# Sums of squares of query and key blocks: squares split in two fp32r parts, four single-pass matmuls with ones instead of two fp32 ones

## The chip, the cores and the metric

The kernel is one program on one core of a Trainium2 chip. The metric is device time in microseconds (us), the median of several executions. Profiles are of one execution each. The engines are PE (TensorE), DVE (VectorE), ACT (ScalarE), POOL (GpSimd) and SP (SyncE, which here only starts DMAs); each has its own in-order stream of instructions, and they wait for each other by semaphores.

## What is computed

One inference step of a two-layer decoder on 512 prompt tokens and 8 x 4 sample tokens. What matters here is the projection of the queries and the shared keys, and the norm over each head's 128 channels:

```python
def rms_norm(x, g):
    xf = x.astype(jnp.float32)
    y = xf * lax.rsqrt(jnp.mean(xf * xf, axis=-1, keepdims=True) + EPS)
    return (y * g.astype(jnp.float32)).astype(x.dtype)

def shared_kv(x, pos, norm_kv, w_kv, k_norm):
    kv = rms_norm(x, norm_kv) @ w_kv
    k, v = jnp.split(kv, [QK_DIM], axis=-1)
    k = rope(rms_norm(k.reshape(B, T, N_HEADS, 2, HEAD_DIM), k_norm), pos)

def diff_query(x, pos, norm_g, w_in, q_norm):
    h = rms_norm(x, norm_g) @ w_in
    q, z = jnp.split(h, [QK_DIM], axis=-1)
    q = rope(rms_norm(q.reshape(B, T, N_HEADS, 2, HEAD_DIM), q_norm), pos)
```

Before it stands a layer with a short convolution, after it the attention of prompt and samples and the output projection.

## The kernel before

The kernel has three stages: the convolution layer (`seven_products`), the projection to queries, gates, keys and values together with the scores of the samples against the cached keys (`project_and_score`), and attention with the output projection (`attend_and_project`). The change lies in the second, from about 950 to 1940 us.

**Blocks and steps.** The second stage makes 64 blocks of 128 output channels for 544 tokens (`T`, two groups of `GT` = 272), in the order `KINDS = "qzkv"`: 16 query blocks (0 to 15), 16 gate blocks (16 to 31), 16 key blocks (32 to 47), 16 value blocks. The loop `for n in range(N)` runs on each engine. In step n PE multiplies block n in fp32r, a 32-bit format that it reads in a single pass: 64 matmuls with the rounded weight (`hi_part`, L1728), in two halves, then 32 with its remainder (`lo_part`, L1736), in two halves. A plain fp32 matmul is shown as two records in the trace and as one instruction in the program.

**The norm of a block.** The rest of block n - 1 is done in step n. When its last matmul is done DVE takes it out of PSUM (`evacuate`, L1631); ACT squares it (`square`, L1538, into `r`, a part of the tile `work`); PE adds the squares over the 128 partitions by two fp32 matmuls with a matrix of ones (`sum_squares`, L1744), which stand between `hi_part` and `lo_part`; ACT makes 1/sqrt of the sums (`norm_scale`, Ln at L112 and Exp at L116, with a table load before each). DVE's `finish`, which scales, rotates and copies (L1652 to L1659), comes one step later still: in step n it treats block n - 2 and fills `h_tile`. ACT stores the tile to DRAM (`keep`, L1509), and for key blocks PE transposes it (`turn_tile`, L1758) between the halves of `lo_part`.

**Other work in the streams.** On ACT each step also holds the rounding of the next block's weight (`split_hi`, L1503), behind the square; every even step ends with the scaling of the next two blocks' raw weights (`scale_pair`, 16 instructions, L1491), and some with the laying out of queries (L1556) or the moving of scores (L1569). DVE makes the weight's remainder (`split_lo`, L1620), behind `finish`. From step 18 on both share in the scores of the cached keys, which are cut in units: DVE transposes a unit (two instructions of L1670), PE multiplies it (`score`, L1779). A step has two to four units, named A to D by their place: A's transposes stand right behind `evacuate` on DVE, those of B, C and D behind `split_lo`; on PE A is multiplied behind `hi_part`, C at the step's end, D amid the next step's `hi_part`. Two buffers hold transposed units.

**Semaphores.** In the first stage `gate_step` counts three operations (`GATES = 3`) in each of eight rounds and `cg_scaled` one more.

## Time and profile before

| | us |
|---|---|
| median of 3 runs | 2448.53 |
| lowest, highest | 2445.89, 2450.52 |
| the profiled execution | 2448.32 |
| its span, first to last instruction | 2446.5 |

| engine | busy us, share of the span |
|---|---|
| PE | 2340.5 (96%) |
| DVE | 1683.8 (69%) |
| ACT | 1240.0 (51%) |
| POOL | 106.2 (4%) |

The mean granted clock of TensorE is 0.987 of full speed. The second stage divides into query blocks (to about 1180 us), gate blocks (to 1402), key blocks (to 1672) and value blocks (to 1939). The chain that ended last has 82% of its length on PE. A timeline row gives the start, the length, the engine, the line and the tiles of an instruction, and in brackets how long the engine was idle before it and for what.

### The profile page before, as it was taken

How to read it: one execution, taken by the hardware profiler on the slowest of the kernel's cores; microseconds unless marked ns; L12 is line 12 of the kernel's file. 1: busy time of each engine (PE TensorE's matmuls, PEld its weight loads, DVE VectorE, ACT ScalarE, POOL GpSimd, SP SyncE). 2: the span in 40 equal slices, each digit the busy share in tenths (PEclk: the TensorE clock that was granted, in tenths of full speed). 3: DMA queues.
4: the chain of work that ended last, by engine and by line, in shares of the span. 5: the costliest groups of instructions: out<-in, count | busy, mean ns of one | idle time of the engine just before them, and what ended most of it. 6: DMA issues, size and time to landing. Idle time of an engine off the chain costs nothing.

```text
span 2446.5 us, 49394 instructions
## 1 busy us (share of the span) xinstructions
PE 2340.5 (96%) x20006; PEld 2039.7 (83%) x20006; DVE 1683.8 (69%) x1984; ACT 1240.0 (51%) x2236; POOL 106.2 (4%) x69
## 2 busy tenths in 40 slices
PE   5999999999998995999999999999999989899998
PEld 3999999999998995999999998999999733355555
DVE  6888788888886881545789887877667667633311
ACT  5544444444443443777555578777555445521111
POOL 3000000000000111000000000000000022300000
PEclk9999999999999997999999999999999999999999
DMA  5343444344358665334477787877889899999998
GB/s 194 89 131 104 136 132 131 105 124 132 101 170 298 200 210 201 103 109 156 159 263 265 257 291 259 281 279 255 284 313 312 300 380 422 385 362 380 390 407 300
DMA packets 383750, 573.24 MB, mean 234 GB/s; under 512 B 19577, under 2 KB 304754, under 8 KB 364274
## 3 DMA queue, kind: packets, MB, share of 16 engines
q1 hardware_dynamic: 305858, 461.55, 54.6%
q10 hardware_dynamic: 77536, 108.26, 12.3%
q8 instruction: 158, 2.59, 0.4%
q14 instruction: 70, 0.57, 0.1%
q0 software_dynamic: 128, 0.26, 0.0%
HBM read 509.36 MB, written 60.65 MB: 233 GB/s over the span
## 4 chain that ended last, share of the span: by engine, by line
PE 82%; DVE 6%; DMA 5%; ACT 4%; issue 2%; SPq 0%; ACTq 0%; POOL 0%; DVEq 0%
PE psum L1076 21%; PE psum L1728 18%; PE psum L1080 11%; PE psum L1736 9%; PE psum L2434 8%; PE psum L1779 4%; PE psum L2513 4%; DMA left<-in_w_out_a_dram 2%; DMA w_raw<-in_w_in_b_dram 2%; DVE h_keys_turned L1670 1%; PE psum L2492 1%; PE psum L1744 1%; PE psum L2473 1%; DMA w_raw<-in_w_kv_dram 1%; ACT w_raw L1491 1%
## 5 line engine op out<-in xcount | busy, mean ns | idle before, releaser
L1728 PE MATMUL psum<-x_hi,w_hi 128*128 128x272 f32 x2048 | 434.9, 293 | 23.6 <-ACT w_hi L683 23.6
L1728 PE MATMUL psum<-x_lo,w_hi 128*128 128x272 f32 x2048 | 426.2, 289 | 0.0
L452 ACT ACTIVATE left_rounded<-left 128x1024 fp32r<-128x1024 f32 x280 | 295.2, 1056 | 190.7 <-PE psum L1080 173.4
L1076 PE MATMUL psum<-right_a_rounded,left_rounded 128*128 128x272 f32 x2560 | 352.5, 290 | 7.8 <-DVE right_a_rounded L771 3.2
L763 DVE TENSOR_TENSOR left_rounded<-left,left_rounded 128x1024 fp32r<-128x1024 f32 x280 | 342.1, 1224 | 21.8 <-ACT left_rounded L452 21.2
L1728 PEld LDWEIGHTS psum<-x_hi,w_hi 128*128 128x128 f32 x2048 | 322.5, 190 | 40.6 <-ACT w_hi L683 23.9
L1076 PEld LDWEIGHTS psum<-right_a_rounded,left_rounded 128*128 128x128 f32 x2560 | 335.4, 190 | 8.9 <-issue 8.9
L1728 PEld LDWEIGHTS psum<-x_lo,w_hi 128*128 128x128 f32 x2048 | 322.3, 189 | 0.0
L1670 DVE STREAM_TRANSPOSE h_keys_turned<-h_ring 128x1024 f32<-128x1024 f32 x256 | 299.9, 1215 | 19.2 <-PE psum L1779 9.7
L1736 PE MATMUL psum<-x_hi,w_lo 128*128 128x272 f32 x2048 | 284.1, 294 | 0.0
L1076 PE MATMUL psum<-right_b_rounded,left_rounded 128*128 128x272 f32 x1920 | 265.6, 291 | 8.2 <-DVE work L790 6.8
L1736 PEld LDWEIGHTS psum<-x_hi,w_lo 128*128 128x128 f32 x2048 | 264.1, 188 | 8.4 <-issue 4.9
L1076 PEld LDWEIGHTS psum<-right_b_rounded,left_rounded 128*128 128x128 f32 x1920 | 252.0, 190 | 9.3 <-ACT left_rounded L452 8.1
L1491 ACT ACTIVATE w_raw<-w_raw,params 128x256 f32<-128x256 f32 x496 | 201.6, 495 | 85.2 <-DMA w_raw<-in_w_kv_dram 64.4
L1620 DVE TENSOR_TENSOR w_lo<-w_raw,w_hi 128x2048 fp32r<-128x2048 f32 x63 | 143.8, 2282 | 77.1 <-ACT w_hi L1503 77.1
L1080 PE MATMUL psum<-right_a_rounded,left_rounded 128*128 128x272 f32 x1280 | 185.9, 287 | 0.7 <-DVE left_rounded L763 0.7
L1080 PEld LDWEIGHTS psum<-right_a_rounded,left_rounded 128*128 128x128 f32 x1280 | 169.9, 188 | 1.0 <-DVE left_rounded L763 1.0
L1080 PE MATMUL psum<-right_b_rounded,left_rounded 128*128 128x272 f32 x960 | 140.3, 288 | 1.6 <-DVE left_rounded L763 1.6
L1779 PE MATMUL psum<-h_keys_turned,h_q_blocks 128*16 128x128 f32 x4096 | 136.5, 274 | 4.4 <-DVE h_keys_turned L1670 4.3
L2513 PE MATMUL psum<-ring,work 128*8 128x512 f32 x1024 | 136.3, 605 | 3.8 <-issue 3.8
L1503 ACT ACTIVATE w_hi<-w_raw 128x2048 fp32r<-128x2048 f32 x63 | 119.9, 1903 | 26.7 <-PE psum L1736 24.2
L1080 PEld LDWEIGHTS psum<-right_b_rounded,left_rounded 128*128 128x128 f32 x960 | 128.3, 189 | 1.8 <-DVE left_rounded L763 1.8
(251 smaller groups left out, 2729.6 us busy)
## 6 DMA issues: line engine op xcount, KB each, us to landing
h_ring<-in_cache_k_dram SPq DMA_DIRECT2D x256, 512.0 KB, 6.3
ring<-in_cache_v_dram SPq DMA_DIRECT2D x128, 1024.0 KB, 8.4
left<-in_w_in_a_dram SPq DMA_DIRECT2D x128, 512.0 KB, 4.0
w_raw<-in_w_kv_dram SPq DMA_DIRECT2D x16, 2048.0 KB, 12.8
w_raw<-in_w_in_b_dram SPq DMA_DIRECT2D x15, 2048.0 KB, 9.4
left<-in_w_out_a_dram SPq DMA_DIRECT2D x32, 512.0 KB, 5.7
wo_raw<-in_w_out_b_dram SPq DMA_DIRECT2D x32, 512.0 KB, 8.7
ring<-in_w_out_b_dram SPq DMA_DIRECT2D x16, 1024.0 KB, 6.5
```

What stands on the lines that cost most here:

```text
L452: act.activation(arena.left_high(q), arena.left(LEFT[mm], n), ACT.Copy).then_inc(hi_ready, 1)
L763: dve.tensor_tensor(arena.left_low(name, n), arena.left(name, n), arena.left_high(q).bitcast(F32), ALU.subtract).then_inc(lo_ready, 1)
L1076: pe.matmul(to, wh[:, k * P:(k + 1) * P], arena.right(RIGHT[mm], low)[:, k * GT:(k + 1) * GT], start=(mm in OPENS and k == 0 and low == 0) ...
L1080: last = pe.matmul(to, wl[:, k * P:(k + 1) * P], arena.right(RIGHT[mm], 0)[:, k * GT:(k + 1) * GT], start=False, stop=(k == EDGE - 1), ski ...
L1491: ins = act.activation(wk, wk, ACT.Copy, scale=m.PAR[:, gain + k:gain + k + 1])
L1620: dve.tensor_tensor(columns(m.PAIR_LO, n), src, tiles(m.WH[n % 2][:, :].bitcast(F32)), ALU.subtract).then_inc(lo_ready, 1)
L1670: dve.transpose(kth[u % 2][:, pair * 2 * QUAD:(pair + 1) * 2 * QUAD].rearrange("p (s x) -> p s x", s=2), ring[:, n % NRING * HALF:(n % NRI ...
L1728: pe.matmul(psum[n % 2][:, g, 0:GT], m.WH[n % 2][:, k * P:(k + 1) * P], x[:, k * T + g * GT:k * T + (g + 1) * GT], start=(k == 0 and x is ...
L1736: last = pe.matmul(psum[n % 2][:, g, 0:GT], w[:, k, :], m.XH[:, k * T + g * GT:k * T + (g + 1) * GT], start=False, stop=(k == KT - 1), ski ...
L1779: last = pe.matmul(bank[a * TURN:a * TURN + QN, u // 2 % 2, :, u % 2, :], qblk[half % 2][:, ch * QN:(ch + 1) * QN], keys[:, :, a * 4 + c, ...
L2434: last = pe.matmul(m.PS[:, A + b, :], w, (yh, yl)[x][:, (at_k + k) * SEQ:(at_k + k + 1) * SEQ], start=(at_k + k == 0 and not low and x == ...
L2513: last = pe.matmul(m.PS[c * B:c * B + 2 * NEW, OUT, :], wt[i % 2][:, weights_at(p, c):weights_at(p, c) + 2 * NEW], ring[v % NR][:, c * 512 ...
```

## The change

The square is split into a part rounded to fp32r and the remainder, and four fp32r matmuls with ones take the place of two fp32 ones.

- ACT: behind each square a Copy writes it, rounded, to `sq_high`. That memory is the block's own `h_tile` slot seen as fp32r, so the Copy also waits until the tile of two blocks ago has been stored (`scratch_out`) and transposed (`turned`).
- DVE: `split_square(n - 1)` subtracts the rounded part from the square into `sq_low`, which is the memory of the square itself, seen as fp32r. It stands behind the transposes of unit A and ahead of `finish(n - 2)`.
- PE: `sum_squares` waits for DVE's subtraction (`sq_split`), not for ACT's square, and has four matmuls.
- A rounded matrix of ones is made once, on DVE.
- In the first stage one semaphore is given up: `cg_scaled` becomes a fourth count of `gate_step`. The same instructions stand in the same order.

The diff, cut to its core (the rest renumbers the waits on `gate_step` and creates `sq_split`):

```diff
     m.ONES = sb("ones", [P, P])
+    m.ONES_ROUNDED = sb("ones_rounded", [P, P], F32R)
...
-GATES = 3
+GATES = 4
...
-        cg_scaled, us_step, u_ready = sem("cg_scaled"), sem("us_step"), sem("u_ready")
+        us_step, u_ready = sem("us_step"), sem("u_ready")
...
             pool.wait_ge(gate_step, GATES * EDGE)
-            pool.wait_ge(cg_scaled, EDGE)
...
                 if part == 3 and mm == 1:
-                    act.wait_ge(gate_step, GATES * i + 1)
+                    act.wait_ge(gate_step, GATES * i + 2)
...
-                    scaled(cg, rs2).then_inc(cg_scaled, 1)
+                    scaled(cg, rs2).then_inc(gate_step, 1)
...
-        tile = [sb(f"tile{s}", [P, T]) for s in range(2)]
+        with nc.sbuf_tensor("h_tile_rounded", [P, 2 * T], F32R) as tile_rounded:
+            pass
+        both_tiles = sb("tile", [P, 2 * T])
+        tile, sq_high = ([t[:, s * T:(s + 1) * T] for s in range(2)] for t in (both_tiles, tile_rounded))
+        sq_low = [m.WORK_ROUNDED[:, (2 + s) * T:(3 + s) * T] for s in range(2)]
...
                 if normed(n):
                     act.activation(r[s][:, :], plain[s][:, :], ACT.Square).then_inc(sq_ready, 1)
+                    act.wait_ge(sq_ready, 2 * norms_before(n) + 1)
+                    after(act, scratch_out[s], 16 * kept_in_slot(n))
+                    after(act, turned, turns_before(n - 1))
+                    act.activation(sq_high[s], r[s][:, :], ACT.Copy).then_inc(sq_ready, 1)
...
+            def split_square(n):
+
+                if normed(n):
+                    s = n % 2
+                    dve.wait_ge(sq_ready, 2 * norms_before(n) + 2)
+                    dve.tensor_tensor(sq_low[s], r[s][:, :], sq_high[s].bitcast(F32), ALU.subtract).then_inc(sq_split, 1)
+
...
             dve.wait_ge(tables_in, 32)
+            dve.tensor_copy(m.ONES_ROUNDED[:, :], m.ONES[:, :])
             split_lo(1)
...
                 if "A" in units:
                     turn_unit(units["A"])
+                if n >= 1:
+                    split_square(n - 1)
                 if n >= 2:
                     finish(n - 2)
...
             def sum_squares(n):
                 if normed(n):
-                    pe.wait_ge(sq_ready, norms_before(n) + 1)
-                    for g in range(G):
-                        last = pe.matmul(psum[n % 2][:, g, 0:GT], m.ONES[:, :], r[n % 2][:, g * GT:(g + 1) * GT],
-                                         start=True, stop=True)
+                    pe.wait_ge(sq_split, norms_before(n) + 1)
+                    for part in (sq_high[n % 2], sq_low[n % 2]):
+                        for g in range(G):
+                            last = pe.matmul(psum[n % 2][:, g, 0:GT], m.ONES_ROUNDED[:, :], part[:, g * GT:(g + 1) * GT],
+                                             start=(part is sq_high[n % 2]), stop=(part is sq_low[n % 2]), skip_group_check=True)
                     last.then_inc(summed, 1)
```

On DVE, step 41 of the program before (block 40 is evacuated, block 39 finished, block 42's weight split; L1670 are transposes of cached keys, L1681 one of scores):

```order
L1631 TENSOR_TENSOR work<-psum,rs 128x544
L1670 STREAM_TRANSPOSE h_keys_turned<-h_ring 128x1024 x2
L1652 SCALAR_TENSOR_TENSOR h_tile<-work,params 128x544
L1655 STREAM_SHUFFLE work<-h_tile 32x544
L1656 TENSOR_TENSOR work<-work 32x544
L1657 TENSOR_TENSOR h_tile<-h_tile,work 32x544
L1658 TENSOR_TENSOR h_tile<-h_tile,work 32x544
L1659 COPY k_sample<-h_tile 128x32
L1620 TENSOR_TENSOR w_lo<-w_raw,w_hi 128x16x128
L1670 STREAM_TRANSPOSE h_keys_turned<-h_ring 128x1024 x2
L1681 STREAM_TRANSPOSE h_scores_turned<-psum 128x512
```

And the same step of the changed kernel:

```order
L1639 TENSOR_TENSOR work<-psum,rs 128x544
L1685 STREAM_TRANSPOSE h_keys_turned<-h_ring 128x1024 x2
L1646 TENSOR_TENSOR work_rounded<-work,h_tile_rounded 128x544
L1667 SCALAR_TENSOR_TENSOR h_tile<-work,params 128x544
L1670 STREAM_SHUFFLE work<-h_tile 32x544
L1671 TENSOR_TENSOR work<-work 32x544
L1672 TENSOR_TENSOR h_tile<-h_tile,work 32x544
L1673 TENSOR_TENSOR h_tile<-h_tile,work 32x544
L1674 COPY k_sample<-h_tile 128x32
L1628 TENSOR_TENSOR w_lo<-w_raw,w_hi 128x16x128
L1685 STREAM_TRANSPOSE h_keys_turned<-h_ring 128x1024 x2
L1696 STREAM_TRANSPOSE h_scores_turned<-psum 128x512
```

The subtraction L1646 has come ahead of `finish` (now L1667 to L1674), of the weight's remainder (L1628) and of the next unit's transposes (L1685).

On ACT, from the end of step 40 to step 41, before (scores are moved and stored, a pair of weights scaled, block 40 squared, block 42's weight rounded):

```order
L1569 ACTIVATE h_scores_half<-h_scores_turned 32x32x4 x16
L1575 DMA score_scratch<-h_scores_half 128x512
L1491 ACTIVATE w_raw<-w_raw,params 128x256 x16
L1538 ACTIVATE work<-work 128x544
L1503 ACTIVATE w_hi<-w_raw 128x2048
```

And in the changed kernel:

```order
L1577 ACTIVATE h_scores_half<-h_scores_turned 32x32x4 x16
L1583 DMA score_scratch<-h_scores_half 128x512
L1495 ACTIVATE w_raw<-w_raw,params 128x256 x16
L1542 ACTIVATE work<-work 128x544
L1546 ACTIVATE h_tile_rounded<-work 128x544
L1507 ACTIVATE w_hi<-w_raw 128x2048
```

The Copy L1546 stands between the square (now L1542) and the weight's rounding.

On PE, step 41 from the score of unit A to the second half of `lo_part`, before:

```order
L1779 MATMUL psum<-h_keys_turned,h_q_blocks 16x4x32 x16
L1744 MATMUL psum<-work,ones 128x272 x2
L1736 MATMUL psum<-x_hi,w_lo 128x272 x16
L1758 MATMUL psum<-ident,h_tile 128x128 x4
L1761 MATMUL psum<-ident,h_tile 16x128 x2
```

And in the changed kernel:

```order
L1798 MATMUL psum<-h_keys_turned,h_q_blocks 16x4x32 x16
L1763 MATMUL psum<-h_tile_rounded,ones_rounded 128x272 x2
L1763 MATMUL psum<-work_rounded,ones_rounded 128x272 x2
L1754 MATMUL psum<-x_hi,w_lo 128x272 x16
L1777 MATMUL psum<-ident,h_tile 128x128 x4
L1780 MATMUL psum<-ident,h_tile 16x128 x2
```

One fp32 row of two has become two fp32r rows of two, at the same place.

## Rows read from the trace of the kernel before

**Rows 1.** Stretches (us): busy us (count) by engine, granted clock, DMA share, GB/s.

```profile
960.00:1180.00 220.00, 220.00 (x1690) 217.14 (x1689) 109.34 (x144) 159.85 (x238) 0.00 (x0) 0.99 0.38 124
...
1474.00:1720.00 246.00, 244.22 (x2812) 226.90 (x2811) 195.96 (x221) 184.64 (x384) 2.58 (x7) 1.00 0.79 271
```

**Rows 2.** Waits of PE, 950 to 1900 us: total us, times, longest.

```profile
PE psum L1779 <- DVE h_keys_turned L1670: 3.7, 4, 1.6
```

**Rows 3.** Groups by line on PE: count | busy us, mean ns | idle before.

```profile
L1736 PE MATMUL psum<-x_hi,w_lo 128*128 128x272 f32 x2048 | 284.1, 294 | 0.0
...
L1744 PE MATMUL psum<-work,ones 128*128 128x272 f32 x128 | 36.2, 405 | 0.0
```

**Rows 4.** Timeline of DVE, evacuations at block ends: start us, us, what [idle before].

```profile
1164.55 0.72 DVE L1631 TENSOR_TENSOR work<-psum,rs 128x544 f32<-128x544 f32 x1 [3.21 <-PE psum L1736]
...
1177.53 0.72 DVE L1631 TENSOR_TENSOR work<-psum,rs 128x544 f32<-128x544 f32 x1 [5.94 <-PE psum L1736]
...
1189.58 0.72 DVE L1631 TENSOR_TENSOR work<-psum,rs 128x544 f32<-128x544 f32 x1 [2.29 <-PE psum L1736]
```

**Rows 5.** Timeline of a query block's odd step, all engines.

```profile
1022.49 0.78 DVE L1652 SCALAR_TENSOR_TENSOR h_tile<-work,params 128x544 f32<-128x544 f32 x1
...
1026.48 0.18 DVE L1659 COPY q_sample<-h_tile 128x32 f32<-128x32 f32 x1
...
1026.84 0.64 ACT L1538 ACTIVATE work<-work 128x544 f32<-128x544 f32 x1
...
1029.31 2.29 DVE L1620 TENSOR_TENSOR w_lo<-w_raw,w_hi 128x2048 fp32r<-128x2048 f32 x1 [2.65 <-ACT w_hi L1503]
...
1029.70 1.08 PE L1744 MATMUL psum<-work,ones 128*128 128x272 f32 x4
```

**Rows 6.** Timeline of step 41, a key block's odd step, all engines.

```profile
1554.89 1.25 DVE L1670 STREAM_TRANSPOSE h_keys_turned<-h_ring 128x1024 f32<-128x1024 f32 x1 [1.03 <-DMA h_ring<-in_cache_k_dram]
...
1555.01 6.51 ACT L1491 ACTIVATE w_raw<-w_raw,params 128x256 f32<-128x256 f32 x16 [0.43 <-ACT h_scores_half L1569]
...
1556.05 0.74 DVE L1652 SCALAR_TENSOR_TENSOR h_tile<-work,params 128x544 f32<-128x544 f32 x1
...
1560.03 0.18 DVE L1659 COPY k_sample<-h_tile 128x32 f32<-128x32 f32 x1
...
1561.42 0.64 ACT L1538 ACTIVATE work<-work 128x544 f32<-128x544 f32 x1
...
1562.91 1.19 PE L1744 MATMUL psum<-work,ones 128*128 128x272 f32 x4
...
1563.89 2.29 DVE L1620 TENSOR_TENSOR w_lo<-w_raw,w_hi 128x2048 fp32r<-128x2048 f32 x1 [3.68 <-ACT w_hi L1503]
...
1565.95 0.60 PE L1758 MATMUL psum<-ident,h_tile 128*128 128x128 f32 x4
...
1566.10 2.36 DVE L1670 STREAM_TRANSPOSE h_keys_turned<-h_ring 128x1024 f32<-128x1024 f32 x2
```

**Rows 7.** Timelines of PE and ACT in steps 41, 33, 39, 47.

```profile
1568.70 1.07 PE L1779 MATMUL psum<-h_keys_turned,h_q_blocks 128*16 128x128 f32 x32
...
1422.17 0.64 ACT L1538 ACTIVATE work<-work 128x544 f32<-128x544 f32 x1
...
1425.01 1.18 PE L1744 MATMUL psum<-work,ones 128*128 128x272 f32 x4
...
1525.28 0.64 ACT L1538 ACTIVATE work<-work 128x544 f32<-128x544 f32 x1
...
1528.45 1.19 PE L1744 MATMUL psum<-work,ones 128*128 128x272 f32 x4
...
1662.38 0.64 ACT L1538 ACTIVATE work<-work 128x544 f32<-128x544 f32 x1
...
1663.87 1.18 PE L1744 MATMUL psum<-work,ones 128*128 128x272 f32 x4
```

**Rows 8.** DMA issues, 1474 to 1720 us: count, KB each, median us to landing.

```profile
k_scratch<-h_tile ACTq DMA_DIRECT2D x14, 256.0 KB, 3.2
```

More of the change, by code:

```diff
@@ L815, in make_u @@
                 h4, c4 = halves(b1), halves(cg)
-                dve.wait_ge(cg_scaled, i + 1)
+                dve.wait_ge(gate_step, GATES * i + 1)
                 dve.tensor_tensor(up[:, :, 2:2 + SEQ].rearrange("p b (g t) -> p b g t", g=G), h4[:, :, :, 0:GP], c4[:, :, :, 0:GP],
@@ L850, in make_y @@
             def make_y(i):
-                dve.wait_ge(gate_step, GATES * i + 3)
+                dve.wait_ge(gate_step, GATES * i + 4)
                 dve.tensor_tensor(b2, b2, cg, ALU.mult).then_inc(y_ready, 1)
@@ L857, in last_y @@
                 row, col = where
-                dve.wait_ge(gate_step, GATES * i + 3)
+                dve.wait_ge(gate_step, GATES * i + 4)
                 if n:
@@ L930, in conv_extras @@
                     if mm == 3:
-                        dve.wait_ge(gate_step, GATES * i + 2)
+                        dve.wait_ge(gate_step, GATES * i + 3)
                         scaled(cg, rs).then_inc(gate_step, 1)
@@ L1366, in project_and_score @@
         block_done, evacuated = sem("block_done"), sem("evacuated")
-        sq_ready, summed, r_step, tile_ready = sem("sq_ready"), sem("summed"), sem("r_step"), sem("tile_ready")
+        sq_ready, sq_split, summed, r_step, tile_ready = sem("sq_ready"), sem("sq_split"), sem("summed"), sem("r_step"), sem("tile_ready")
         turned, rows_ready, granted, dve_step = sem("turned"), sem("rows_ready"), m.granted, sem("dve_step")
```

## The prediction

> **What bounds the kernel now.** I read the busy times by stretch first, then who waits for whom, then single steps of the timeline. In the stretch of the query blocks PE is busy all the time, in that of the key blocks for 244.2 of 246.0 us [rows 1]. Between 950 and 1900 us PE waits 3.7 us in all for DVE's transposes of cached keys, at most 1.6 at once [rows 2]. So this stage lasts as long as PE has work, and work taken off PE is time gained, as long as ACT and DVE still hand over in time. DVE is busy 196 and ACT 185 of the 246 us of the key blocks [rows 1]: both have room on average. The question is whether they have it at the places where the change puts something.
>
> **What PE saves.** The fp32 sums are 128 records and 36.2 us busy, 1.13 us for each of 32 blocks [rows 3]; but ends of matmuls are modelled, and neighbours overlap. A better price is from whole steps. The evacuations at the block ends of two neighbouring steps are 12.98 us apart (1164.55 to 1177.53) where a sum is in the step, and 12.05 us in the next (1177.53 to 1189.58), a gate block's, which has none and is otherwise the same [rows 4]. So the sum costs 0.93 us. The 12.05 us are 96 fp32r matmuls of the same shape, 0.1255 each, and each of them has its own weight load, as the new ones have. Four cost 0.50 us. The gain is 0.42 us a step (0.58 from the busy times: 1.13 less four of 284.1/2048, 0.139, in rows 3), and 32 x 0.42 = 13.4 us, at most 18.6.
>
> A row shows 0.1255 us from one 272-column matmul to the next [rows 4]. The Trainium skill (TensorE: Matmul & The Clock Gate, Back-to-back issue gap) gives columns/2.4 + 2.5 ns, here 116 ns; an estimate from that page makes four of them 0.46 us and the whole gain 14.9 us. The trace's spacing is wider, and the sum goes by the trace.
>
> **What ACT and DVE get.** The trace has no such Copy; the square before it, of the same 128 x 544 elements, takes 0.64 [rows 5], and I take 0.65 (the 128 x 2048 rounding would give a quarter of about 1.9, 0.5). The subtraction is a 128 x 544 pass on DVE; the evacuation of that size takes 0.72 and the scaling 0.78 [rows 4, 5], and I take 0.72. That is 21 us more on ACT and 23 on DVE, beside PE's work where there is room. What costs is the order. `split_square` stands ahead of `finish`, `split_lo` and the transposes of units C and D on DVE, and waits for ACT. Until now DVE did `finish` while ACT was late; now it stands still until the square and its Copy are there, and everything behind comes that much later. ACT is late in the odd steps, because the even step ends with `scale_pair`, 6.5 us [rows 6].
>
> **Query blocks.** In the odd step ACT squares at 1026.84 and PE comes to the sum at 1029.70 [rows 5]. Square 0.64, Copy 0.65, subtraction 0.72 and some 0.1 for the hand-overs end at 1028.95: 0.7 us are left, so PE does not wait. That margin holds when all comes earlier, since ACT's row of work starts from PE's previous sum. `finish` was done from 1022.49 to 1026.66 and now follows at 1028.95: 4.15 us to 1033.1, then the weight's remainder (2.2) to 1035.3. The next evacuation, due about 1034.4, comes 0.9 us late; PE needs that half of PSUM only one block later, and the even step's square has no `scale_pair` ahead of it. The gain stays whole, 16 x 0.42 = 6.7 us. If Copy and subtraction took 0.7 more together, nothing would be lost yet.
>
> **Key blocks, step 41 in full.** [rows 6, 7] Unit A is transposed by 1556.1. ACT moved scores and scaled weights until 1561.42, and then squared; PE was at the sum at 1562.91. DVE did `finish` from 1556.05 to 1560.2, idled 3.68 us for the rounded weight, split it from 1563.89 to 1566.1 and had unit C transposed at 1568.46; PE wanted C at 1568.70. In the new order: square and Copy from 1561.42 to 1562.7, subtraction to 1563.5, `finish` (4.15) to 1567.7, remainder (2.2) to 1569.9, C (2.3) to 1572.2. From the start of the square to C's end that is 10.7 us with hand-overs, against 7.0 before. PE would come to C 5.79 us after the start of its sum (1562.91 to 1568.70), now 5.37. So PE's wait in an odd step of the key blocks is
>
> wait = (start of square - start of sum) + 10.7 - 5.37 = (start of square - start of sum) + 5.3.
>
> Here it is -1.49 + 5.3 = 3.8 us. It falls in three pieces: at the sum (square + 2.1 is 1563.5: 0.6), at `turn_tile`, which needs `finish` (1567.7 against 1565.95 less 0.42 plus 0.6: 1.5), and at C (the remaining 1.7). Nothing gives it back: PE was never idle, so what it starts late ends late.
>
> **All steps of the key blocks.** The lateness of the square, start of square less start of sum, is -2.84 in step 33 (the first of eight), -3.17 in step 39 and -1.49 in step 47 (the last) [rows 7]; the other odd ones are -4.88 (35), -7.8 (37), -2.58 (43) and -3.21 (45). By the formula PE waits 2.5 in step 33, 0.4 in 35, nothing in 37, 2.1 in 39, 3.8 in 41, 2.7 in 43, 2.1 in 45 and 3.8 in 47. In step 35 I take 1.7 for 0.4: ACT there waits for the weights, whose DMA SP starts only behind pages that wait for DVE's transposes of step 33, and those are now late. Even steps have the square early, 5.6 us and more ahead of the sum, and wait for nothing; step 36 is an exception, where PE waits 1.6 already [rows 2] because DVE is late, and the subtraction and ACT's Copy make it 1.2 more. The sum is 2.5 + 1.7 + 1.2 + 0 + 2.1 + 3.8 + 2.7 + 2.1 + 3.8 = 19.9 us. The gain of 16 x 0.42 is already taken off on the other side, so the key blocks come out at 19.9 - 6.7 = 13.2 us longer.
>
> **What costs nothing.** The Copy also waits for the store of the tile of two blocks ago; such stores land 3.2 us after their issue by the median [rows 8], and where the square is early (4.4 us behind the issue of the store, in step 39 to 40) another 6 us pass before PE needs the sum. The making of the rounded ones, one DVE pass of about 0.2 us, lies where DVE waits for ACT before the first block. The renumbered `gate_step` counts the same operations in the same order and PE's row there is untouched: 0, with a bound of a few tenths of a us either way over eight rounds.
>
> **The sum.** 2448.3 (the profiled execution; the median is 0.2 higher) - 13.4 + 19.9 = 2454.8 us.
>
> **The rivals.**
>
> *The whole gain.* If DVE's waits in `split_square` hid beside other waits, as the 3.68 us in step 41 suggest at first sight, PE would only lose its fp32 passes: 2448.3 - 13.4 = 2434.9, with the busy-time price 2429.7. For it: PE is the bound and DVE is idle 50 of 246 us in the key blocks. Against it: the 3.68 us idle lay behind `finish`; the new wait lies ahead of it, and C came only 0.24 us before PE needed it. It decides whether 10.7 us from square to C hold. 12%.
>
> *Part of the loss vanishes.* In steps 35 and 43 the square is late because `scale_pair` waits for weights by DMA. If the loads do not move with PE, a later PE finds them there, and the 1.7 and 2.7 us go; if the passes are also shorter (0.5 for the Copy, 0.66 for the subtraction), each of the six other waits loses 0.2. That gives 2454.8 - 4.4 - 1.2 = 2449.2, within 0.2%. 22%.
>
> *The delays feed each other.* DVE's late transposes delay pages, pages delay the weights behind them in SP's queue, the weights delay the next `scale_pair` and square, as I took it in step 35. If that adds 1.4 us in each of the five late steps behind it, the time is 2454.8 + 7 = 2461.8. For it: SP's queue is in order and ACT is busy 185 + 10 of 246 us. Against: in most of these steps the weights had landed before ACT was free. 13%.
>
> *The change does not save passes.* If a matmul with rounded ones and squares took as long as half of an fp32 one, four would cost 0.93 and only the waits stay: 2448.3 + 19.9 = 2468.2. Against it: the other fp32r matmuls of this shape run at 0.1255. 4%.
>
> **How the numbers follow.** My forecast has 49%: 2454.8 us, itself between 2450 and 2460 by the bounds of Copy, subtraction and hand-overs over seven waits. A measurement of this kernel can tell about 0.2%, 4.9 us, from no change: faster is under 2443.6, slower above 2453.4. Faster gets the whole gain and a corner of the partial case, 0.15. Within 0.2% lie most of the partial case and the lower part of my own, 0.28. Slower is the rest, 0.57. The range leaves out the whole gain at one end and the last rival at the other: 2444 to 2464.
>
> **What would show it.** Right, if the sums take 0.5 us of PE in each step and the query steps are about 12.55 us apart; if DVE shows idle time ahead of the subtraction, for ACT's Copy, in the odd steps, some 7 us in step 41; if PE's waits for the transposes of keys and for the tile rise from 3.7 to more than 15 us, all in the key blocks; and if the key blocks' stretch grows by about 13 us while the query blocks' shrinks by 6.7. Wrong, if PE shows no waits there (the order was no burden), or if the query steps wait too (Copy or subtraction dearer than 0.7 over what I took), or if gate, value or attention stages change length.

## The result and the profile after

The changed kernel takes 2457.33 us (2455.39 to 2461.61), the kernel before, in the same session on the same chip, 2449.81 us (2445.89 to 2450.64). The ratio is 1.0033, with a 95% interval of 1.0024 to 1.0042: slower, by about 7.5 us. The forecast was 2454.8 us, within 2444 to 2464. The profiled execution took 2457.54 us, with a span of 2455.8.

The evacuations that stand in the same place of each block cut the program in stages. These are DVE's rows in the timeline of the changed kernel, at the start of the query, gate, key and value steps; [rows 4] has the one of 1177.53 us before:

```profile
967.89 0.72 DVE L1639 TENSOR_TENSOR work<-psum,rs 128x544 f32<-128x544 f32 x1 [3.94 <-PE psum L1754]
...
1169.35 0.72 DVE L1639 TENSOR_TENSOR work<-psum,rs 128x544 f32<-128x544 f32 x1 [2.71 <-PE psum L1754]
...
1407.64 0.72 DVE L1639 TENSOR_TENSOR work<-psum,rs 128x544 f32<-128x544 f32 x1 [0.66 <-PE psum L1754]
...
1699.00 0.72 DVE L1637 TENSOR_TENSOR h_tile<-psum,rs 128x544 f32<-128x544 f32 x1 [2.57 <-DMA k_scratch<-h_tile]
```

| stage, from evacuation to evacuation | before | after | change |
|---|---|---|---|
| up to the first query evacuation | 969.95 | 967.89 | -2.1 |
| query steps (16) | 207.58 | 201.46 | -6.1 |
| gate steps (16) | 237.35 | 238.29 | +0.9 |
| key steps (16) | 275.55 | 291.36 | +15.8 |
| value steps, to the last evacuation | 248.54 | 249.04 | +0.5 |
| from there to the end | 507.53 | 507.76 | +0.2 |

The first row is chance: over nine kernels whose first stage computes the same, that evacuation lay between 966.6 and 971.6 us. So the loss is made in the key steps, and it is larger than the whole gain of the query steps. The first value evacuation waits for a store (in its row), so the border of key and value steps is not PE's alone. From PE's sum in step 33 to its sum in step 48 are 256.08 us before and 272.36 after, 16.3 more; from there to the last evacuation 257.88 and 257.91. All stage lengths, here and in the experiments, are of one profiled execution.

The page of the changed kernel and its window over the key blocks (columns as in [rows 1], where the same stretch is shown) say what PE got from it:

```profile
PE 2330.6 (95%) x20006; PEld 2032.2 (83%) x20006; DVE 1706.1 (69%) x2017; ACT 1261.2 (51%) x2268; POOL 106.1 (4%) x69
```

```profile
1474.00:1720.00 246.00, 229.60 (x2662) 213.67 (x2656) 197.22 (x226) 188.91 (x387) 2.58 (x7) 1.00 0.74 256
```

PE is 9.9 us less busy over the program, DVE 22.3 and ACT 21.2 us more. In the window of 246 us PE now stands 16.4 us idle, where it stood 1.8. Who it waits for between 950 and 1900 us (waiting line and tile, released by; us in all, count, largest), and behind it what DVE's subtraction waits for; [rows 2] has PE's waits before:

```profile
PE psum L1798 <- DVE h_keys_turned L1685: 16.8, 12, 4.0
PE psum L1777 <- DVE k_sample L1674: 5.2, 5, 1.3
PE psum L1763 <- DVE work_rounded L1646: 1.2, 2, 0.6
```

```profile
DVE work_rounded L1646 <- ACT h_tile_rounded L1546: 92.7, 24, 7.8
```

Of 32 subtractions 24 stood waiting for ACT's Copy, 92.7 us together. In query and key steps `finish` stood behind each of them. PE pays for it at three places: at the sum itself (1.2 us), at `turn_tile` (L1777, 5.2) and most at the multiplication of cached keys (L1798, 16.8, where it was 3.7). The new operations, by line (lowest, median and highest ns, first and last start in us):

```profile
L1546 ACT ACTIVATE h_tile_rounded<-work x32: 657/658/662, 969.3 to 1682.8; 128x544 fp32r<-128x544 f32 x32
L1646 DVE TENSOR_TENSOR work_rounded<-work,h_tile_rounded x32: 679/725/727, 970.0 to 1684.3; 128x544 fp32r<-128x544 f32 x32
L1763 PE MATMUL psum<-h_tile_rounded,ones_rounded x64: 284/288/394, 975.7 to 1690.4; 128*128 128x272 f32 x64
```

The Copy is 0.66 us (0.65 was taken) and the subtraction 0.72 (0.72).

**Step 41, worked out ahead, as it came.** DVE's rows, in one piece:

```profile
1555.50 1.25 DVE L1685 STREAM_TRANSPOSE h_keys_turned<-h_ring 128x1024 f32<-128x1024 f32 x1 [1.40 <-DMA h_ring<-in_cache_k_dram]
1561.71 0.72 DVE L1646 TENSOR_TENSOR work_rounded<-work,h_tile_rounded 128x544 fp32r<-128x544 f32 x1 [4.96 <-ACT h_tile_rounded L1546]
1562.35 0.78 DVE L1667 SCALAR_TENSOR_TENSOR h_tile<-work,params 128x544 f32<-128x544 f32 x1
...
1566.45 2.29 DVE L1628 TENSOR_TENSOR w_lo<-w_raw,w_hi 128x2048 fp32r<-128x2048 f32 x1
1568.65 2.36 DVE L1685 STREAM_TRANSPOSE h_keys_turned<-h_ring 128x1024 f32<-128x1024 f32 x2
```

ACT's square (L1542) and Copy (L1546), and the three places at which PE stands:

```profile
1560.35 0.64 ACT L1542 ACTIVATE work<-work 128x544 f32<-128x544 f32 x1
1561.02 0.66 ACT L1546 ACTIVATE h_tile_rounded<-work 128x544 fp32r<-128x544 f32 x1
...
1562.49 0.51 PE L1763 MATMUL psum<-h_tile_rounded,ones_rounded 128*128 128x272 f32 x2 [0.59 <-DVE work_rounded L1646]
...
1566.59 0.66 PE L1777 MATMUL psum<-ident,h_tile 128*128 128x128 f32 x4 [1.35 <-DVE k_sample L1674]
...
1571.07 1.07 PE L1798 MATMUL psum<-h_keys_turned,h_q_blocks 128*16 128x128 f32 x32 [1.59 <-DVE h_keys_turned L1685]
```

From the start of the square, 1560.35, to unit C transposed, 1571.01, are 10.66 us; 10.7 was the term. The three pieces are 0.59, 1.35 and 1.59 us, against 0.6, 1.5 and 1.7 forecast. That is 3.5 us; by the intervals from sum to sum PE lost 3.9, some 0.1 more at each stop than the wait in the row. The matmuls of the sum are at 1562.49 + 0.51: they are short. They start late, and so does everything that hangs on `finish`. DVE's idle time ahead of the subtraction is 4.96 us, less than the 7 foretold: 1.40 us went to a wait for pages ahead of the second of unit A's transposes and 1.53 to one ahead of the first, 2.9 together, where the kernel before waited 1.03 us there [rows 6].

### The profile page after: what moved, and what is told of

Same layout as the page of the kernel before. It is cut to its first block, busy times and chain, and to the rows that moved or that the text cites. A ratio compares the mean times of both kernels' runs of the same rounds, so it can differ in the third digit from the quotient of the medians.

```text
span 2455.8 us, 49487 instructions
## 1 busy us (share of the span) xinstructions
PE 2330.6 (95%) x20006; PEld 2032.2 (83%) x20006; DVE 1706.1 (69%) x2017; ACT 1261.2 (51%) x2268; POOL 106.1 (4%) x69
## 4 chain that ended last, share of the span: by engine, by line
PE 75%; DVE 8%; ACT 6%; DMA 6%; issue 3%; SPq 0%; ACTq 0%; POOL 0%; DVEq 0%
PE psum L1076 21%; PE psum L1746 15%; PE psum L1080 11%; PE psum L2453 8%; PE psum L1754 7%; PE psum L2532 4%; PE psum L1798 3%; ACT w_raw L1495 2%; DMA w_raw<-in_w_kv_dram 2%; DVE h_keys_turned L1685 2%; DMA left<-in_w_out_a_dram 2%; PE psum L2511 1%; PE psum L2492 1%; DMA w_raw<-in_w_in_b_dram 1%; ACT h_scores_half L1577 1%
## 5 line engine op out<-in xcount | busy, mean ns | idle before, releaser
L1685 DVE STREAM_TRANSPOSE h_keys_turned<-h_ring 128x1024 f32<-128x1024 f32 x256 | 299.8, 1214 | 21.5 <-DMA h_ring<-in_cache_k_dram 12.0
L1754 PE MATMUL psum<-x_hi,w_lo 128*128 128x272 f32 x2048 | 277.6, 290 | 0.0
L1076 PEld LDWEIGHTS psum<-right_b_rounded,left_rounded 128*128 128x128 f32 x1920 | 253.6, 191 | 9.5 <-ACT left_rounded L452 9.0
L1628 DVE TENSOR_TENSOR w_lo<-w_raw,w_hi 128x2048 fp32r<-128x2048 f32 x63 | 143.7, 2281 | 35.0 <-ACT w_hi L1507 34.9
L1798 PE MATMUL psum<-h_keys_turned,h_q_blocks 128*16 128x128 f32 x4096 | 137.4, 275 | 17.8 <-DVE h_keys_turned L1685 17.8
L1798 PEld LDWEIGHTS psum<-h_keys_turned,h_q_blocks 128*16 128x16 f32 x4096 | 101.0, 96 | 38.2 <-DVE h_keys_turned L1685 18.7
```

The source lines that it names most:

```text
L1076: pe.matmul(to, wh[:, k * P:(k + 1) * P], arena.right(RIGHT[mm], low)[:, k * GT:(k + 1) * GT], start=(mm in OPENS and k == 0 and low == 0) ...
L1628: dve.tensor_tensor(columns(m.PAIR_LO, n), src, tiles(m.WH[n % 2][:, :].bitcast(F32)), ALU.subtract).then_inc(lo_ready, 1)
L1685: dve.transpose(kth[u % 2][:, pair * 2 * QUAD:(pair + 1) * 2 * QUAD].rearrange("p (s x) -> p s x", s=2), ring[:, n % NRING * HALF:(n % NRI ...
L1754: last = pe.matmul(psum[n % 2][:, g, 0:GT], w[:, k, :], m.XH[:, k * T + g * GT:k * T + (g + 1) * GT], start=False, stop=(k == KT - 1), ski ...
L1798: last = pe.matmul(bank[a * TURN:a * TURN + QN, u // 2 % 2, :, u % 2, :], qblk[half % 2][:, ch * QN:(ch + 1) * QN], keys[:, :, a * 4 + c, ...
```

## The experiments

Three theories stood. *Order*: what costs is that the subtraction, which waits for ACT, stands ahead of work on DVE that is ready. *Load*: the 23 us more on DVE (or ACT's 21 us) cost, wherever they stand. *Gain*: the fp32r sums save less than 0.42 us a step. After the traces a fourth question came up: step 33, which lost 6.3 us and not 2.5.

**e1_behind_finish.** The same operations, only the place is changed.

```diff
-                if n >= 1:
-                    split_square(n - 1)
                 if n >= 2:
                     finish(n - 2)
+                if n >= 1:
+                    split_square(n - 1)
```

> The subtraction stands behind finish(n - 2) on DVE, ahead of split_lo; all else is the changed kernel. Order theory (the loss comes from what the subtraction holds up on DVE): finish is done while ACT is late, so from the start of the square to the end of unit C's transposes it is 0.65 + 0.65 + 0.72 + 2.2 + 2.3 and hand-overs, 6.7 us instead of 10.7. The waits for C and for the tile go; 0.6 us at the sum stays in steps 41 and 47. Step 36, where the evacuation comes late, becomes worse: finish ends 3.8 us after PE is at the sum, net 2.0 us, or 4.3 if the clock falls after such a wait. The 32 sums give back 12.2 us (0.38 each, as the query steps of the changed kernel showed). Kernel before - 12.2 + 3.2 to 5.5: some 2441 to 2443 us, ratio to before about 0.997. ACT theory (the added Copy on a full ACT is what delays PE): the order on DVE does not matter, the time stays near the changed kernel's 2457.

It took 2444.85 us (before 2450.53), ratio 0.9973 (0.9964 to 0.9982), some 2 us above what was expected. The key steps are 276.46 us, 14.9 less than in the changed kernel, with the load of both engines the same. Load as the cause is refuted and the order shown. PE's waits between 1408 and 1700 us:

```profile
PE psum L1763 <- DVE work_rounded L1646: 5.1, 3, 3.6
PE psum L1798 <- DVE h_keys_turned L1685: 0.9, 2, 0.7
```

Most of what is left comes from one even step. In step 36 the square is early and `finish` late, and now the sum stands behind `finish`; the row and the window are of this kernel, columns as in [rows 1] (the eleventh number is the granted clock):

```profile
1477.32 0.82 PE L1763 MATMUL psum<-h_tile_rounded,ones_rounded 128*128 128x272 f32 x2 [3.61 <-DVE work_rounded L1646]
```

```profile
1478.00:1480.00 2.00, 2.00 (x11) 2.00 (x11) 2.00 (x2) 1.35 (x2) 0.00 (x0) 0.50 0.00 0
```

The granted clock is 0.50 behind the wait of 3.61 us. The two intervals beside this sum lost 4.7 us, the sums of steps 41 and 47 another 1.9.

**e7_by_parity.** What follows from e1: behind `finish` in the odd steps, where ACT is late, ahead of it in the even ones.

```diff
-                if n >= 1:
+                if n >= 1 and n % 2 == 0:
                     split_square(n - 1)
                 if n >= 2:
                     finish(n - 2)
+                if n % 2:
+                    split_square(n - 1)
```

> The subtraction stands behind finish in odd steps (where ACT is late by scale_pair) and ahead of it in even steps, as in the changed kernel. Order theory: 0.6 us at the sum in steps 41 and 47 and 1.1 in step 36 are left, without the 3.6 us wait of step 36 and its clock fall; kernel before - 12.2 + 2.3: about 2440 us, 4 us less than with the subtraction always behind finish (2444.85). ACT theory: no difference from that one.

2442.42 us (before 2450.01), ratio 0.9970 (0.9959 to 0.9981); the key steps are 273.10 us, 2.5 less than before the change, the shortest of any version that keeps the remainder in the key blocks. The time is 2.4 us above the 2440 expected. From the sum of step 35 to that of step 36 are 17.62 us and not 21.21 as in e1. Of the 6.7 us that 16 x 0.42 would give in the key steps 2.5 have come; PE still waits 4.9 us there, where it waited 1.8 before the change:

```profile
PE psum L1800 <- DVE h_keys_turned L1685: 2.8, 4, 1.6
PE psum L1765 <- DVE work_rounded L1646: 1.2, 2, 0.6
PE psum L1779 <- DVE k_sample L1674: 0.9, 1, 0.9
```

**e4_ahead_of_a.** The other way: the same subtraction one place further ahead.

```diff
-                if "A" in units:
-                    turn_unit(units["A"])
                 if n >= 1:
                     split_square(n - 1)
+                if "A" in units:
+                    turn_unit(units["A"])
```

> The subtraction stands ahead of unit A's transposes too, one place earlier on DVE. Order theory: the 2.3 us of A now also follow the late square, so the way from square to C grows from 10.7 to 13.0 us, and PE loses 2.3 us more in each of the eight late steps (33, 35, 36, 39, 41, 43, 45, 47; 35 may stay free): 16 to 18 us more than the changed kernel, about 2474 us, and up to 6 us on top where single waits of 4 us let the clock fall. ACT theory: ACT's work is the same, so the time is the changed kernel's, 2457.

2476.64 us (2474 expected), ratio 1.0106 (1.0090 to 1.0121); key steps 308.50 us, 17.1 more than in the changed kernel, where 16 to 18 was expected. The same line of PE's waits has doubled:

```profile
PE psum L1798 <- DVE h_keys_turned L1685: 33.6, 18, 4.2
```

Three places of one instruction of 0.72 us give key steps of 276.5, 291.4 and 308.5 us. Counted with the waits at unit A, which now fall ahead of the sum, the steps 33, 39, 41, 43, 45 and 47 lost 1.5 to 3.4 us more than in the changed kernel, where 2.3 was expected of each. Behind four of the waits the granted clock fell to 0.50.

**e3_pool.** The subtraction goes to POOL, which has next to nothing else to do in this stage (2.6 us in the second stretch of [rows 1]); DVE is as before the change.

```diff
+            for n in range(N):
+                if normed(n):
+                    s = n % 2
+                    pool.wait_ge(sq_ready, 2 * norms_before(n) + 2)
+                    pool.tensor_tensor(sq_low[s], r[s][:, :], sq_high[s].bitcast(F32), ALU.subtract).then_inc(sq_split, 1)
...
-                if n >= 1:
-                    split_square(n - 1)
```

> The subtraction is done by POOL, which is idle in this stage, and DVE is left as it was before the change. POOL added 1088 columns in 2.6 us, so 1.3 us here. Order theory: PE waits at the sum for (start of square - start of sum) + 2.8: 1.3 us in steps 41 and 47, 0.2 in 43, and 0.4 in step 36; 3 us in all. Kernel before - 12.2 + 3.2: about 2441 us. ACT theory: stays near 2457. If POOL and DVE disturb each other, DVE's passes that run beside POOL's get longer than their 0.7 to 2.3 us, and the time is above 2445.

2444.59 us, ratio 0.9971 (0.9959 to 0.9983). By line, POOL's pass is this, 1.37 us and not 0.72:

```profile
L1481 POOL TENSOR_TENSOR work_rounded<-work,h_tile_rounded x32: 1333/1367/1659, 970.5 to 1672.6; 128x544 fp32r<-128x544 f32 x32
```

PE waits 3.8 us for it, 1.3 at most; the time is some 3.5 us above what was expected. Key steps are 275.98 us: with no new operation in DVE's stream of these steps they are as long as in e1. The order theory is borne out a second time. DVE's stream is not undisturbed, though. In 17 of the 32 blocks one of its passes that runs beside POOL's takes 1.2 to 1.85 us, where the same lines take 0.71 to 0.79 in the kernel before:

```profile
1430.59 1.37 POOL L1481 TENSOR_TENSOR work_rounded<-work,h_tile_rounded 128x544 fp32r<-128x544 f32 x1 [10.23 <-ACT h_tile_rounded L1551]
1430.68 1.85 DVE L1665 SCALAR_TENSOR_TENSOR h_tile<-work,params 128x544 f32<-128x544 f32 x1
```

What that costs PE was not isolated.

**e2_queries_only.** The split in the query blocks alone; key blocks keep their two fp32 matmuls.

```diff
-                if normed(n):
+                if kind_of(n) == "q":
...
-                if normed(n):
+                if kind_of(n) == "k":
+                    pe.wait_ge(sq_ready, norms_before(n) + KT + 1)
+                    for g in range(G):
+                        last = pe.matmul(psum[n % 2][:, g, 0:GT], m.ONES[:, :], r[n % 2][:, g * GT:(g + 1) * GT],
+                                         start=True, stop=True)
+                    last.then_inc(summed, 1)
+                elif normed(n):
```

> Query blocks as in the changed kernel, key blocks with the square, the two fp32 matmuls and DVE's order of the kernel before. Order theory: the query blocks keep their 6.1 us and the key blocks lose nothing: 2450 - 6.1 = about 2444 us, ratio 0.9975, and the key blocks last the 275.5 us of the kernel before (291.4 in the changed one). If some of the loss were spread over other stages (another place of the tiles in memory, the renumbered semaphore), it would stay above 2446.

2442.28 us (about 2444 expected), ratio 0.9971 (0.9961 to 0.9982). The query steps are 201.46 us, as in the changed kernel and in e1 to the hundredth, 6.1 less than before; key steps 275.99, against 275.55 before. The query part of the change is a gain by itself, and the key part all of the loss. It does as well as e7: their medians are 0.1 us apart, e7 being 2.9 us shorter in the key steps and 2.2 longer in the gate steps, where both are the same code; 1.5 of these 2.2 are a fall of the granted clock (below).

**e5_no_remainder.** No subtraction, and only the two matmuls with the rounded square; the sums leave out the remainder. This prices ACT's Copy, which stays, and the two passes.

```diff
-                if n >= 1:
-                    split_square(n - 1)
...
-                    pe.wait_ge(sq_split, norms_before(n) + 1)
-                    for part in (sq_high[n % 2], sq_low[n % 2]):
+                    pe.wait_ge(sq_ready, 2 * norms_before(n) + 2)
+                    for part in (sq_high[n % 2],):
...
-                                             start=(part is sq_high[n % 2]), stop=(part is sq_low[n % 2]), skip_group_check=True)
+                                             start=(part is sq_high[n % 2]), stop=True, skip_group_check=True)
```

> ACT makes the rounded square as in the changed kernel, but DVE's subtraction and PE's two matmuls with the remainder are left out, so the sums miss the remainder. Order theory: DVE waits for no square. PE saves 0.38 + 0.25 = 0.63 us in each of 32 blocks, 20.2 us. The Copy delays the rounding of the weight by 0.65: PE waits 1.1 us for C in steps 41 and 47, 0.4 in 33, 0.7 in 36: 3.3. Kernel before - 17: about 2433 us. ACT theory: the Copy is still there, so the key blocks still lose some 16 us and only the shorter sums help: about 2449.

2437.53 us (about 2433 expected), ratio 0.9948 (0.9934 to 0.9961). That ACT's Copy costs the loss is refuted. The query steps are 197.60 us, 3.9 less than with four matmuls. The first two are still 12.75 and 12.51 us; the other fourteen are 12.31 on the average where they were 12.57, 0.26 us for two matmuls, 0.13 each. The key steps are 273.20 us, 4.4 more than expected. PE waits there between 1395 and 1700 us for three things, though DVE does nothing new:

```profile
PE psum L1796 <- DVE h_keys_turned L1685: 5.6, 6, 1.6
PE psum L1761 <- ACT h_tile_rounded L1546: 1.5, 1, 1.5
PE psum L1775 <- DVE k_sample L1674: 0.5, 1, 0.5
```

My reading, which no run isolates, is that PE now comes to its units sooner than DVE has them transposed, so that the last few us of a gain on PE are not to be had in this stage; e7's waits for the same line would be of this kind.

**e6_filler.** Step 33 cost 6.3 us, where 2.5 was forecast. In the changed kernel PE waited 3.98 us there, and the granted clock fell while it waited and stayed low behind it (PE's row, then windows with columns as in [rows 1]):

```profile
1426.53 1.91 PE L1798 MATMUL psum<-h_keys_turned,h_q_blocks 128*16 128x128 f32 x32 [3.98 <-DVE h_keys_turned L1685]
```

```profile
1424.00:1426.00 2.00, 0.00 (x0) 0.00 (x0) 2.00 (x3) 1.91 (x9) 0.00 (x0) 0.67 0.00 0
1428.00:1430.00 2.00, 2.00 (x17) 1.64 (x8) 2.00 (x3) 0.63 (x1) 0.00 (x0) 0.50 0.38 80
1432.00:1436.00 4.00, 4.00 (x57) 3.64 (x56) 3.73 (x7) 1.80 (x2) 0.00 (x0) 1.00 0.93 251
```

The matmuls of that row are 1.91 us where 1.07 is usual (step 41). To tell the clock's part from the wait's, 24 matmuls whose result nobody reads stand in front of unit C in step 33 alone:

```diff
+                if n == 33:
+                    for _ in range(24):
+                        pe.matmul(m.PS[:, ROWS, 0:GT], m.ONES_ROUNDED[:, :], m.XH[:, 0:GT], start=True, stop=True,
+                                  skip_group_check=True)
```

> The changed kernel with 24 added fp32r matmuls (3.0 us) of a 272-column piece of x with the rounded ones, into an unused bank, just ahead of unit C's score in step 33, where the changed kernel's PE waits 3.98 us and then runs at a granted clock of 0.50. They change no result. Clock theory: PE is done with them before C's transposes are, the granted clock stays 1.0, and from the sum of step 33 to that of step 34 it takes 22.4 - 2.3 = 20.1 us. If the time after the wait is long for another reason (the transposes, the pages), it stays 22.4; if the fill costs what it takes, 25.4.

One execution: 2455.71 us. From this kernel's sum in step 33 to that in step 34 are 20.36 us, against 22.43 without the filler (20.1 expected). Its rows, and the clock behind them:

```profile
1420.45 3.19 PE L1856 MATMUL psum<-x_hi,ones_rounded 128*128 128x272 f32 x24
1424.75 1.07 PE L1798 MATMUL psum<-h_keys_turned,h_q_blocks 128*16 128x128 f32 x32 [1.11 <-DVE h_keys_turned L1685]
```

```profile
1426.00:1430.00 4.00, 4.00 (x36) 3.85 (x38) 4.00 (x5) 2.37 (x3) 0.00 (x0) 1.00 0.60 168
```

So 2.1 us of the 6.3 were the clock's, the rest the wait. But the key steps did not become shorter (291.99 against 291.36). The interval behind the sum of step 35 took 20.03 us in place of 17.06, 3.0 more; the later ones gave back 1.5, and the rest lies behind the last sum, where the evacuation waits for a store. ACT's and PE's rows of step 35 in this kernel:

```profile
1444.17 6.51 ACT L1495 ACTIVATE w_raw<-w_raw,params 128x256 f32<-128x256 f32 x16 [4.49 <-DMA w_raw<-in_w_kv_dram]
...
1456.82 0.66 PE L1777 MATMUL psum<-ident,h_tile 128*128 128x128 f32 x4 [1.06 <-DVE k_sample L1674]
...
1461.39 1.07 PE L1798 MATMUL psum<-h_keys_turned,h_q_blocks 128*16 128x128 f32 x32 [1.69 <-DVE h_keys_turned L1685]
```

`scale_pair` waits 4.49 us for weights and starts at 1444.17; in the changed kernel it starts at 1443.61 without a wait, so the weights do not come earlier because PE does. PE waits 1.06 + 1.69 = 2.75 us. That is the mechanism that the prediction had put into step 35. In the changed kernel it does not show, since PE comes 6.3 us late from step 33 and finds the weights there. One lateness covered the other.

## Why the prediction was right, and where it was not

The direction, the mechanism and the place were right, and the time was 2.5 us short of the median, 2.7 of the profiled execution. Errors in its terms went both ways, and part of the closeness is luck: the two terms together were forecast at 19.9 - 13.4 = 6.5 us and came out at 22.6 - 12.8 = 9.8. In the profiled execution a first stage shorter by 2.1 us, which is chance, covered part of that, and the other stages added 1.6. The forecast also starts from 2448.3, while the kernel before took 2449.81 in the session of the result.

**PE's gain, 0.42 a step.** Measured over the 16 query steps it is 6.12 us, 0.38 each. But two steps pull that down: the first two gained 0.2 each (12.75 and 12.78 us where 12.97 stood), and in the first PE waits 0.18 us for ACT. The other fourteen are 13.27 and 11.86 us in turn, since every other evacuation is late by 0.7, as foreseen, and 12.57 on the average, where 12.55 was forecast. That is a gain of 0.41, and 12.57 less the 12.05 of a step without sum [rows 4] is 0.52, or 0.129 for each new matmul where 0.1255 was taken. In undisturbed key steps the gain is 0.42 (17.22 became 16.80, from sum to sum). The whole is 12.8 us, where 13.4 was said. The price from the busy times, 0.58 a step, is refuted: ends of matmuls are modelled.

The Trainium skill (TensorE: Matmul & The Clock Gate, Back-to-back issue gap) gives the shorter spacing, 0.116 us, from which the estimate of 14.9 us came, as that of isolated matmuls. It does not show here: the new matmuls take 0.129 us, and the measurement decides.

**ACT and DVE.** The copy and the subtraction were right to 0.01 us. The query steps keep their gain, as forecast. The making of the rounded ones, taken as 0.2 us, is 3.43 (DVE, L1699, from 955.27); it fills a gap of DVE in which it had stood 3.51 us idle, and the next pass does not come later for it, so this costs nothing.

**Waits in the key steps.** Each interval from one sum to the next, less that of before, plus 0.42, is what PE lost in a step. Step 41's loss at the sum falls into the interval that ends there, and is counted to step 41:

| step | forecast us | measured us |
|---|---|---|
| 33 | 2.5 | 6.3 |
| 35 | 1.7 | 0.0 |
| 36 | 1.2 | 1.1 |
| 37 | 0 | 0.0 |
| 39 | 2.1 | 2.1 |
| 41 | 3.8 | 3.9 |
| 43 | 2.7 | 1.8 |
| 45 | 2.1 | 3.5 |
| 47 | 3.8 | 3.9 |
| sum | 19.9 | 22.6 |

*Step 33* is the step of the forecast that failed: its formula takes `finish` as 4.15 us and 5.37 us from PE's sum to unit C. But in step 33 block 31 is finished, a gate block, and no tile is transposed by PE, so PE comes to C earlier. DVE's rows of the changed kernel show it:

```profile
1416.29 0.73 DVE L1646 TENSOR_TENSOR work_rounded<-work,h_tile_rounded 128x544 fp32r<-128x544 f32 x1 [5.06 <-ACT h_tile_rounded L1546]
1417.41 3.56 DVE L1660 RECIPROCAL work<-work 128x544 f32<-128x544 f32 x1
...
1424.11 4.61 DVE L1685 STREAM_TRANSPOSE h_keys_turned<-h_ring 128x1024 f32<-128x1024 f32 x4
```

The reciprocal alone is 3.56 us. From the start of the square (1414.93) to PE's start at C (1426.53) are 11.6 us, where 10.7 was taken, and PE is at C at 1422.55, 4.78 behind the start of its sum (1417.77) and not 5.37. These 0.9 and 0.6 make 3.98 us of wait where 2.5 was forecast; and the fall of the granted clock, which no term had, made 6.3 of it. The evidence for the clock's 2.1 is e6, one execution, but the same fall stands in e1 after 3.61 us and in e4 after 4.25.

*Step 35*: the term was the right mechanism in the wrong world. It assumed the weights late and PE on time; e6 has that and shows 2.75 us. With PE late by 6.3 us nothing is left. The rival in which loads stay where they are while PE comes later foresaw just this, but not the size of step 33. For step 43 it foresaw that the whole 2.7 us would go, and 0.9 went.

*Steps 43 and 45*: the lateness of the square was taken from the trace of before, but it moves. ACT's rows of the changed kernel, steps 43 and 45:

```profile
1588.19 6.51 ACT L1495 ACTIVATE w_raw<-w_raw,params 128x256 f32<-128x256 f32 x16 [3.40 <-DMA w_raw<-in_w_kv_dram]
1594.60 0.64 ACT L1542 ACTIVATE work<-work 128x544 f32<-128x544 f32 x1
...
1625.19 6.50 ACT L1495 ACTIVATE w_raw<-w_raw,params 128x256 f32<-128x256 f32 x16 [1.25 <-DMA w_raw<-in_w_kv_dram]
1631.59 0.64 ACT L1542 ACTIVATE work<-work 128x544 f32<-128x544 f32 x1
```

In step 45 `scale_pair` waits 1.25 us for weights. The square starts 2.0 us ahead of the place at which PE would come to its sum (about 1633.56), and by the formula that gives 5.3 - 2.0 = 3.3 us; PE lost 3.5 (0.17 at the sum and 3.31 behind it). The formula holds; its input was of another trace. In step 43 the square is 3.5 us ahead and PE lost 1.8. Thus small errors of -0.9 and +1.4.

The Trainium skill says that the queues of ACT and DVE are strictly first in, first out (TensorE: Matmul & The Clock Gate, Architectural detail: the array is 16× 32×32, not 1× 128×128). The 92.7 us that DVE stood at the subtraction, with `finish` ready behind it in step 41, agree with it.

**The rivals.** The whole gain (2434.9) did not come: the nearest version that computes the whole sums, e7, is at 2442.4, and e5 stayed 4 us above what was expected of it even with no subtraction for DVE to wait at. That loads stay and take part of the loss away was right for step 35, and for a third of step 43. That the delays feed each other was seen at step 45, at 1.4 us: `scale_pair` waits for weights there, for which it did not wait before. What made the weights late no run isolates. That passes are not saved is refuted by the query steps.

**What stays open.** The gate steps, 237.35 us before and 238.29 after, were 237.6 to 241.6 in the experiments, although neither code nor the order of the work differs there. The traces show what the difference consists of. PE waits for transposes of cached keys, 1.3 to 3.7 us in all; and in e1, e3, e5 and e7 the last of these waits, 1.98 to 2.97 us long, is followed by a fall of the granted clock to 0.50. From PE's start behind that wait to the first key evacuation are 17.27 to 17.32 us in these four and 15.76 to 15.77 in the other five kernels, so the fall costs 1.5 us. Less waits and fall the gate steps are 236.1 to 236.4 us in all nine. What sets the waits from one execution to the next was not tried. They are of the size of e1's and e3's distance from e7, so the order among the four best versions, 2442.3 to 2444.9 us, is not settled; that each beats both kernels is.

## What to carry to other kernels

In an in-order queue an instruction costs its place more than its duration: 0.72 us of subtraction gave key steps of 276.5, 291.4 or 308.5 us, by whether it stood behind the ready work, in its middle or ahead of it. So before adding an instruction that waits for another engine, list what stands behind it in its queue and who waits for that, and put it where its input is already there, step by step if steps differ (here by parity), or on an engine that is free (in e3 that lengthened passes of DVE, though). And price each step of a stage by its own neighbours: the first step of a new kind of block was the one that the general formula missed.

## What the runs showed of the hardware that was not expected

A single wait of PE can cost more than its length. Behind waits of 3.98 us (changed kernel, step 33) and 3.61 us (e1, step 36) the granted clock was 0.50, the lower of the two levels, 1.2 GHz, and 1.00 again some 5 us later; in the first case that added 2.1 to 2.3 us. Between 970 and 1720 us the nine traces have ten such falls, at waits of 1.98, 1.99, 2.00, 2.17, 2.97, 3.61, 3.97 (twice), 3.98 and 4.25 us. At four of the longest the clock fell before the wait was over, at the others up to 1.4 us behind it. The shortest are those of the gate steps, for instance in e7:

```profile
1394.32 1.07 PE L1800 MATMUL psum<-h_keys_turned,h_q_blocks 128*16 128x128 f32 x32 [2.00 <-DVE h_keys_turned L1685]
```

```profile
1396.00:1398.00 2.00, 2.00 (x10) 2.00 (x10) 2.00 (x3) 0.19 (x1) 0.00 (x0) 0.50 0.84 262
```

The length of the wait does not decide alone. In e4 two waits of 2.51 and 2.67 us left the granted clock at 1.00, as did all waits up to 1.88 us in the nine traces:

```profile
1650.91 1.07 PE L1798 MATMUL psum<-h_keys_turned,h_q_blocks 128*16 128x128 f32 x32 [2.67 <-DVE h_keys_turned L1685]
```

```profile
1652.00:1654.00 2.00, 2.00 (x16) 2.00 (x17) 1.90 (x4) 1.93 (x3) 0.00 (x0) 1.00 0.87 302
```

What else decides was not tried. Matmuls that nobody reads kept the clock at 1.00 in e6, and gained nothing in the end, since a later wait took the time.

The Trainium skill tells of the two levels and of TensorE idling into the lower one (TensorE: Matmul & The Clock Gate, Part 1), with which these rows agree.

The matmuls with ones take 0.13 us each in the query steps, by the steps' lengths and by the difference of e5, and the stream beside them 0.1255. A subtraction of 128 x 544 elements is 1.37 us on POOL and 0.72 on DVE, and while POOL's ran, a pass of DVE beside it took 0.4 to 1.1 us more than usual (e3).
